# Packed 64x32 inverse in the levels of a triangular solve

### What does this kernel compute?

```python
def wkv_scan(r, decay, k, v, kk, a, state0):
    def step(S, inp):
        r_t, w_t, k_t, v_t, kk_t, a_t = inp
        sa = jnp.einsum('bhij,bhj->bhi', S, -kk_t)
        S = (S * w_t[:, :, None, :] + sa[..., None] * (kk_t * a_t)[:, :, None, :]
             + v_t[..., None] * k_t[:, :, None, :])
        y = jnp.einsum('bhij,bhj->bhi', S, r_t)
        return S, y
```

### Which lines change?

Up to blocks of 32 the inverse is block-diagonal. The new code holds its two 32x32 diagonal blocks side by side as 64x32 per unit (`y_blk`, `z_blk`) and multiplies by these in all levels; the masks of the first four levels spread `W` to 64x64 again. In the last level `off` (the off-diagonal block, cut out of the gram matrix, with a block of zeros ahead) and `w_low` take the place of `bm` and the masked `w_mat`. ScalarE now copies `Q` to `z_blk` and, for the second chunk, across; VectorE transposes `z_blk` to `y_blk`, for which the next level's `W` waits. Before the last level `z_blk` is spread to `z_mat`, and the last copy fills its upper right block only.

```diff
+            out["near_p"] = np.concatenate([same & (s < t) & (s // BLK == t // BLK), same & (s <= t)], 1)
...
@@ ScalarE: back
-                    wait(act, z_ready, LP * t + l)
-                    nc.scalar.activation(y_mat[u][:].rearrange("p (n m) l -> p n (m l)", n=NCH), ps_q, ACT.Copy).then_inc(y_ready, 1)
-                    act.wait_ge(y_ready, (LP - 1) * t + l + 1)
+                    nc.scalar.activation(by_banks(z_blk[u]), ps_z, ACT.Copy).then_inc(z_copied, 1)
+                    act.wait_ge(z_copied, (LP - 1) * t + l + 1)
                     for g in range(2):
-                        last = nc.scalar.activation(y_cross[half(1 - g)], y_mat[u][half(g), units_of(CROSSED), :], ACT.Copy)
-                    last.then_inc(y_crossed, 1)
-                l = LEVELS[mode] - 1
-                yield LEVEL_AT * l + 3.2
-                act.wait_ge(q_written, LP * t + l + 1)
-                nc.scalar.activation(z_mat[u][:].rearrange("p (n m) l -> p n (m l)", n=NCH), ps_q, ACT.Copy).then_inc(z_ready, 1)
+                        last = nc.scalar.activation(crossed_z(t)[half(1 - g)], z_blk[u][half(g), units_of(CROSSED)], ACT.Copy)
+                    last.then_inc(z_ready, 1)
+                if mode == "p":
+                    l = LEVELS[mode] - 1
+                    yield LEVEL_AT * l + 3.2
+                    act.wait_ge(q_written, LP * t + l + 1)
+                    need(act, t, "z_spread")
+                    for g in range(2):
+                        rows = slice(g * HD, g * HD + BLK)
+                        last = nc.scalar.activation(z_mat[u][rows, :, BLK:].rearrange("p (n m) l -> p n m l", n=NCH),
+                                                    ps_z[rows].rearrange("p n (m l) -> p n m l", m=PAIRS), ACT.Copy)
+                    last.then_inc(z_ready, 1)
...
@@ VectorE: front
+                    if split:
+                        wait(dve, w_written, LP * t)
+                        dve.wait_ge(head_sums_ready, 1)
+                        last = nc.vector.tensor_scalar(off[:, (1 + n * PAIRS) * BLK:(1 + (n + 1) * PAIRS) * BLK].rearrange("p (c l) -> p c l", c=PAIRS),
+                                                       c4(ps[:])[:, :, BLK:CH], const("upper"), None, ALU.mult)
...
-                        wait(dve, u_written, 2 * (t - 1))
-                        nc.vector.tensor_tensor(z_mat[u][:], bm[u][:, :, 0, :], repeated(const("pairs"), UNITS), ALU.mult).then_inc(ready["z2"], 1)
+                        wait(dve, q_written, LP * (t - 1))
+                        nc.vector.tensor_tensor(z_blk[u], bm[u][:, :, 0, 0:BLK], bm[u][:, :, 0, BLK:CH], ALU.add).then_inc(ready["z1"], 1)
+                        need(dve, t, "z1")
+                        nc.vector.tensor_tensor(z_blk[u], z_blk[u], repeated(const("pairs"), UNITS), ALU.mult).then_inc(ready["z2"], 1)
...
@@ VectorE: back
-                    nc.vector.tensor_tensor(w_mat.rearrange("p (n m) l -> p n m l", n=NCH), ps_w.rearrange("p n (m l) -> p n m l", m=PAIRS),
-                                            level.rearrange("p (n m) l -> p n m l", n=NCH), ALU.mult).then_inc(w_ready, 1)
+                    if l < len(WIDTHS) - 1:
+                        for n in range(NCH):
+                            last = nc.vector.tensor_tensor(w_mat[:, units_of(n)].rearrange("p m (k l) -> p m k l", k=2), over_blocks(ps_w[:, n]),
+                                                           in_blocks(const("levels")[:, l * CH:(l + 1) * CH], PAIRS), ALU.mult)
+                        last.then_inc(w_ready, 1)
+                    else:
+                        nc.vector.tensor_scalar(w_low[:, 0:UNITS * BLK].rearrange("p (n w) -> p n w", n=NCH), ps_w, const("lower"), None,
+                                                ALU.mult).then_inc(w_ready, 1)
                     if l < L - 1:
+                        yield LEVEL_AT * l + 3.3
+                        dve.wait_ge(z_copied, (LP - 1) * t + l + 1)
+                        nc.vector.transpose(y_blk[u].rearrange("p m l -> p (m l)"), z_blk[u].rearrange("p m l -> p (m l)")).then_inc(y_ready, 1)
+                    if l == len(WIDTHS) - 2:
                         yield LEVEL_AT * l + 4
-                        dve.wait_ge(y_ready, (LP - 1) * t + l + 1)
-                        nc.vector.transpose(z_mat[u][:, units_of(1 - CROSSED), :].rearrange("p m l -> p (m l)"),
-                                            y_mat[u][:, units_of(1 - CROSSED), :].rearrange("p m l -> p (m l)"))
-                        dve.wait_ge(y_crossed, (LP - 1) * t + l + 1)
-                        nc.vector.transpose(crossed_z(t).rearrange("p m l -> p (m l)"),
-                                            y_cross.rearrange("p m l -> p (m l)")).then_inc(z_ready, 1)
+                        wait(dve, u_written, 2 * (t - 1))
+                        nc.vector.tensor_tensor(z_mat[u].rearrange("p m (k l) -> p m k l", k=2), over_blocks(z_blk[u].rearrange("p m l -> p (m l)")),
+                                                in_blocks(const("block"), UNITS), ALU.mult).then_inc(ready["z_spread"], 1)
...
@@ TensorE: back
                             for g in range(2):
-                                last = nc.tensor.matmul(ps_level[half(side(n, g)), level_cols(n, c)], bm[u][half(g), unit(n, c), 0, :],
-                                                        y_mat[u][half(g), unit(n, c), :], start=True, stop=True)
+                                k = unit(n, c)
+                                a = bm[u][half(g), k, 0, :] if l < len(WIDTHS) - 1 else off[half(g), k * BLK:(k + 2) * BLK]
+                                last = nc.tensor.matmul(ps_level[half(side(n, g)), level_cols(n, 0, c)], a, y_blk[u][half(g), k, :], start=True, stop=True)
...
-                                z, w = crossed_z(t)[at, c, :] if n == CROSSED else z_mat[u][at, unit(n, c), :], w_mat[at, unit(n, c), :]
-                                q_cols = level_cols(n, PAIRS + c)
-                                last = nc.tensor.matmul(ps_level[half(g), q_cols], z if l < L - 1 else w, w if l < L - 1 else z, start=True, stop=True)
+                                k = unit(n, c)
+                                w = w_mat[at, k, :] if l < len(WIDTHS) - 1 else w_low[at, k * BLK:(k + 2) * BLK]
+                                z = crossed_z(t)[at, c, :] if n == CROSSED else z_blk[u][at, k, :]
+                                last = nc.tensor.matmul(ps_level[half(g), level_cols(n, 1, c)], w, z, start=True, stop=True)
```

More of the change, by code:

```diff
@@ L806 @@
 WIDTHS = (4, 8, 16, 32, 64)
+BLK = 32
 def shape_constants():
@@ L819, in shape_constants @@
            "stream_cols": np.broadcast_to((np.arange(NS // 2)[:, None] == t // SL).reshape(1, -1), (P, NS // 2 * HD)),
-           "eye": s == t, "pairs": (s // 2 == t // 2) & (s <= t)}
+           "eye": s == t, "pairs": ((s % BLK // 2 == t // 2) & (s % BLK <= t))[:, 0:BLK], "upper": s < BLK, "lower": s >= BLK,
+           "block": s // BLK == t // BLK}
     for mode, size in (("p", CH), ("s", SL)):
@@ L823, in shape_constants @@
         out[f"gram_{mode}"] = np.concatenate([same & (s < t), same & (s <= t)], 1)
+        if mode == "p":
+            out["near_p"] = np.concatenate([same & (s < t) & (s // BLK == t // BLK), same & (s <= t)], 1)
         out[f"run_{mode}"] = np.broadcast_to(np.arange(PAIRS * P)[None, :] % size != 0, (P, PAIRS * P))
     out["levels"] = np.concatenate([(s // w == t // w) & (s % w >= w // 2) & (t % w < w // 2) | (s == t)
-                                    for w in WIDTHS], 1)
+                                    for w in WIDTHS[:-1]], 1)
     return {k: np.ascontiguousarray(v, np.float32) for k, v in out.items()}
@@ L1291, in rwkv_phase @@
         bonus = sb2("bonus", [P, UNITS])
-        z_mat, y_mat = ([sb(n, [P, UNITS, CH])[:], second(3, i, 2).rearrange("p (m l) -> p m l", m=UNITS)]
-                        for i, n in enumerate(("z_mat", "y_mat")))
+        z_mat, yz = ([sb(n, [P, UNITS, CH])[:], second(3, i, 2).rearrange("p (m l) -> p m l", m=UNITS)]
+                     for i, n in enumerate(("z_mat", "yz")))
+        y_blk, z_blk = ([x.rearrange("p m l -> p (m l)")[:, i * UNITS * BLK:(i + 1) * UNITS * BLK].rearrange("p (m l) -> p m l", m=UNITS) for x in yz]
+                        for i in range(2))
+        z_cross = [at(f"z_cross{i}", [P, PAIRS, BLK], AT_XS1 + XS_TILES * P + PW + P + i * PAIRS * BLK)[:] for i in range(2)]
         w_mat = w_temp[:].rearrange("p (m l) -> p m l", m=UNITS)
-        z_cross, y_cross = at("z_cross", [P, PAIRS, CH], AT_XS1 + XS_TILES * P + PW + P)[:], at("y_cross", [P, PAIRS, CH], AT_SPARE - PAIRS * CH)[:]
+        w_low = w_temp[:]
+        off = at("off", [P, (1 + UNITS) * BLK], AT_SPARE - (1 + UNITS) * BLK)
         rhs, u_tok = sb("rhs", [P, UNITS, HD]), sb("u_tok", [P, UNITS, HD])
@@ L1332, in rwkv_phase, with level_cols, by_banks, crossed_z @@
         level_banks = ps_level[:].rearrange("p (n k w) -> p n k w", n=NCH, k=2)
-        ps_w, ps_q = level_banks[:, :, 0, :], level_banks[:, :, 1, :]
```

(54 more changed lines are left out.)

### Where does the old version spend its time?

The page is one execution under the profiler, slowest core; times in us unless marked ns, Lnnn a source line. Parts: engine busy times, 40 slices in busy tenths (PEclk is TensorE's granted clock), DMA queues, the critical chain, the costliest instruction groups (busy, mean ns, idle before and its releaser), DMA issues. The chain is left out here.

```text
span 1640.3 us, 46809 instructions
## 1 busy us (share of the span) xinstructions
PE 1591.8 (97%) x20218; PEld 1301.9 (79%) x20218; DVE 806.8 (49%) x1153; ACT 879.3 (54%) x1833; POOL 498.8 (30%) x354
## 2 busy tenths in 40 slices
PE   8999999999999899999998999999999997999999
PEld 7788888888888788899986777777777876777787
DVE  4344544454445531121226677667677677544432
ACT  6466566656665631222237777777777776224320
POOL 1423221222121012221223456455556456400000
PEclk9999999999999999999999999999999999999999
DMA  6323211122113543433353232232232236286652
GB/s 244 88 82 94 70 51 61 55 73 61 60 43 116 196 134 123 135 105 106 114 174 125 70 93 79 73 93 69 83 87 89 81 97 206 70 318 225 206 173 77
DMA packets 136302, 184.43 MB, mean 112 GB/s; under 512 B 59153, under 2 KB 88337, under 8 KB 135842
## 3 DMA queue, kind: packets, MB, share of 16 engines
q1 hardware_dynamic: 129186, 170.83, 32.3%
q10 hardware_dynamic: 6912, 10.62, 1.8%
HBM read 122.42 MB, written 59.55 MB: 111 GB/s over the span
## 5 line engine op out<-in xcount | busy, mean ns | idle before, releaser
L681 PE MATMUL a_ps_proj<-a_w_hi,a_x_hi 128*128 128x512 f32 x384 | 157.6, 410 | 2.5 <-ACT a_qk L431 1.4
L681 PE MATMUL a_ps_proj<-a_w_hi,a_x_lo 128*128 128x512 f32 x384 | 151.6, 395 | 0.0
L681 PE MATMUL a_ps_proj<-a_w_lo,a_x_hi 128*128 128x512 f32 x384 | 151.1, 393 | 0.0
L584 DVE SCALAR_TENSOR_TENSOR a_stage<-a_ps_s,a_new_bias 128x256 f32<-128x256 f32 x64 | 27.2, 425 | 241.5 <-PE a_ps_s L708 235.8
L2529 PE MATMUL r_ps_gate<-gate_w_hi,gate_x_hi 128*128 128x512 f32 x272 | 119.2, 438 | 5.2 <-PEq L66 3.4
L1187 DVE SCALAR_TENSOR_TENSOR j_out<-j_ps,j_rest,j_part 128x512 f32<-128x512 f32 (+2 forms) x45 | 29.0, 644 | 184.0 <-ACT j_last_cols L1131 139.1
L2529 PE MATMUL r_ps_gate<-gate_w_lo,gate_x_hi 128*128 128x512 f32 x272 | 111.6, 410 | 0.0
L360 POOL TENSOR_TENSOR a_xT<-a_xT,a_row 128x1024 f32<-128x1024 f32 x17 | 40.4, 2374 | 228.2 <-DMA a_row<-scratch_rstd 220.0
L469 ACT ACTIVATE a_stage<-a_stage,a_small 128x640 f32<-128x640 f32 (+4 forms) x128 | 95.8, 751 | 1.5 <-DVE a_small L592 1.5
L1061 POOL TENSOR_TENSOR j_v_prev<-j_v_prev,shift_x 128x512 f32<-128x512 f32 x17 | 22.2, 1307 | 228.3 <-DMA j_v_prev<-scratch_v_raw 216.7
L1129 ACT ACTIVATE j_part<-j_last_cols,j_shift_in 128x1 f32<-128x1 f32 x45 | 13.2, 294 | 141.7 <-PE j_ps L1220 141.7
(11 more groups left out here) (414 smaller groups left out, 4677.6 us busy)
## 6 DMA issues: line engine op xcount, KB each, us to landing
a_xT<-in_x_T SPq DMA_DIRECT2D x17, 512.0 KB, 3.4
scratch_xT<-a_xT SPq DMA_DIRECT2D x17, 512.0 KB, 2.6
raw<-scratch_xT SPq DMA_DIRECT2D x17, 512.0 KB, 4.8
scratch_gates<-r_gate_out SPq DMA_DIRECT2D x34, 256.0 KB, 2.4
z_gate<-scratch_gates SPq DMA_DIRECT2D x17, 512.0 KB, 4.6
a_x<-in_x_prompt SPq DMA_DIRECT2D x16, 512.0 KB, 3.6
o_x<-in_x_prompt SPq DMA_DIRECT2D x14, 512.0 KB, 4.9
out_y_prompt<-o_y SPq DMA_DIRECT2D x14, 512.0 KB, 2.9
```

The source lines that it names most:

```text
L584: nc.vector.scalar_tensor_tensor(out=out[:, :, OLD:WIN], in0=ps_new, scalar=SCALE, in1=new_bias[:, 2 * c:2 * c + 2, :], op0=ALU.mult, op1= ...
L681: mm = nc.tensor.matmul(ps_proj[:], a[n % 2][:, k, :], w[:, k, g * AW:(g + 1) * AW], start=(k == 0 and i == 0), stop=(k == KT - 1 and i == 2))
```

### What were the times without the change?

| | before |
|---|---|
| runs, us | 1639.38, 1639.85, 1644.26 |
| median, us | 1639.85 |
| profiled execution: span, us | 1640.3 |
| TensorE matmul busy | 1591.8 us (97%) |
| TensorE weight load busy | 1301.9 us (79%) |
| VectorE busy | 806.8 us (49%) |
| ScalarE busy | 879.3 us (54%) |
| GpSimd busy | 498.8 us (30%) |

### What was expected?

The prediction took TensorE as the bound (busy 30.70 us of a 31 us stretch). Products counted 0 us, waits and masks +0.4 us for each of 16 tiles: 1639.9 + 6 = 1646 us, between 1630 and 1660.

### Did it help?

Run time went up by 1.6%.

| | before | after |
|---|---|---|
| median, us (before: the three runs above and one more) | 1641.32 (1639.38 to 1644.26, 4 runs) | 1666.57 (1664.2 to 1674.97, 4 runs) |
| ratio after/before | | 1.0158, 95% interval 1.0133 to 1.0184 |
| profiled execution: span, us | 1640.3 | 1663.8 |
| TensorE matmul busy | 1591.8 us | 1591.1 us |
| VectorE busy | 806.8 us | 821.9 us |

What follows compares the result with a forecast made beforehand.

Steps and rivals of the forecast that it cites:

- Fewer columns give back nothing: Level products on TensorE: moving side falls from 64 to 32 columns, weight side holds the pace, so 0 us change.
- The strongest way to the other side: Level products: 320 instructions a tile at 5 ns less, 26 us over 16 tiles, about 1620 us; faster by over 0.3%: chance 0.25.
- The turning enters the chain: Levels: VectorE's turning (0.43 us) now stands between ScalarE's copy and products; in the last level TensorE waits about 1 us.
- 0.4 us of it comes back at the last mask: Last level: of the wait 0.4 us returns, as the second turning goes (0.40) and the mask shrinks from 0.65 to 0.4.
- Two masks for one, +0.15 us each: Masks of the other levels become two operations, about +0.15 us each, partly hidden by gate products.
- +0.4 us for each of 16 tiles: Sum of the effects in a tile, taken over 16 tiles: 6 us slower in all.

### Why the prediction had the direction and missed the size

The forecast was 1646 us, slower by 6, between 1630 and 1660; measured were 1666.57 us against 1641.32, slower by 25. The main cause is a wait that the forecast did not look for. The first inverse of a tile is now made by two dependent VectorE operations (sum of two halves, then mask) instead of one; the second falls beside an unrelated GpSimd operation and is drawn out from 0.43 to 1.43 us, and in 13 of the 16 prompt tiles TensorE waits about 1.15 us for what follows (in the tile of the streams 4.3 us instead of 2.05). In two tiles where the second operation was not drawn out, TensorE did not wait. With GpSimd's operation held back until the second is done the ratio to the kernel before fell from 1.0158 to 1.0068, 15 of the 25 us. The second cause is the order on VectorE in the last level: with the turning moved up and the spreading moved behind the last mask, the ratio fell on to 0.9994, the other 10 us or so. GpSimd is in this one too: the decay of the state, behind which the turning stood, takes 1.49 us there and 0.42 us where no GpSimd operation runs beside it, and the spreading 1.39 us instead of 0.65. That is read from the rows; GpSimd was not held back at that place.

- **Fewer columns give back nothing: right, within a hair.** The step priced 16 products of 32 columns on 64x64 weights as those of 64, since instructions with 2 columns went no faster than those with 64 on two quadrants (28 and 27 ns each). Measured, a batch of 32 instructions went from 0.69 to 0.67 us, and TensorE's busy time over the kernel from 1591.8 to 1591.1 us. The strongest way to the other side, 5 ns less for each instruction and 1620 us, did not come about. The Trainium skill, "TensorE: Matmul & The Clock Gate", section "LDWEIGHTS (loading the stationary operand)", makes the time of a weight load depend on the weights' columns alone; an estimate by its formula is 53 ns for 64. The pace in the trace agrees: 28 ns an instruction over two quadrants are 56 ns between two instructions of one. The row of a single weight load is longer, 0.14 us, and overlaps those of its neighbours, so it is the pace that bears this out and not the length of a load.
- **The turning enters the chain: right where it was looked for, without effect elsewhere.** For the last level the forecast had VectorE busy with the decay of the state and a TensorE wait of about 1 us; measured 0.74 us. In the first three turnings the distances from `Q` to `W` changed from 2.00, 1.99 and 1.42 to 1.98, 1.95 and 1.65 us: gate products lie between, and the ScalarE copy became shorter (0.38 for 0.60 us) by about half of what the turning (0.43 us) adds. In the tile read, TensorE did not wait ahead of these three.
- **0.4 us of it comes back at the last mask: wrong.** From `W` to `Q` it took 1.75 us before and 1.72 after. The mask did shrink (0.47 us), but the diff puts the spreading to 64x64 ahead of it, 1.39 us on VectorE, which the forecast had not costed. So the last level alone cost 0.71 us a tile, 11 us over 16 tiles, more than the 0.4 us that the forecast had for all of the tile. It is a double bound: with the turning alone moved up, the wait appeared behind the mask and the kernel stayed at 1.0161 of the kernel before.
- **Two masks for one, +0.15 us each: too high.** The two overlap and take 0.76 us together against 0.69; no level became longer by it.
- **The failed step is the sum, "+0.4 us for each of 16 tiles".** It is too small even by the forecast's own terms: about 1 us of wait less 0.4 is 0.6 us, and four levels at up to 0.15 us bring it to 1.2 at most, which is 1650 to 1659 us; nothing is named that would take 0.2 us off. And it counted the levels only and left out the front of the tile, where the diff makes one operation into two and adds a cut at the gram matrices. There, from the last level of one tile to the first of the next, 1.06 us a tile were lost (mean, 13.91 to 14.97 us), and the additional wait in the tile of the streams. The rows for it were in the trace before: the mask that ended at 1040.95, and GpSimd's split that began at 1040.84 and lasted 2.52 us. Measured per tile: 1.41 us, from 30.67 to 32.08.

What stays open: the additional cut (0.34 us, twice a tile) makes TensorE wait 5.7 us in all for a PSUM bank, once in each tile, and it was not taken away by itself. With all three changes of order (GpSimd's split held back, the last turning moved up, the spreading moved behind the last mask) these waits are still there (5.8 us) and the median is that of the kernel before. In the profiled execution of that kernel a tile takes 30.84 us against 30.67 before: the five levels are shorter (16.57 for 16.76 us) and the way from the last level to the next first is longer (14.28 for 13.91 us). That execution was the slowest of its ten (1647.78 us), so whether the packed form gains something elsewhere that makes up for the cut is not shown.

### What carries over to other kernels?

Where one engine bounds a finely ordered kernel, half the data in its instructions is worth nothing until a row shows that their length depends on it; what the new layout adds between the instructions (one more dependent operation, one more in front of a mask) is paid in full wherever the slack was already used. For each operation added on VectorE, look in the timeline at what GpSimd does at that moment, not only at the operation's usual length; and when an operation has two lengths in one trace (here 0.42 and 1.49 us), look at what ran beside the longer one before moving anything behind it. And when moving an operation brings nothing, look whether the wait reappeared one step later before taking its cost for nothing.

### What did the runs show of the hardware?

A VectorE operation with both inputs in SBUF, started while a GpSimd operation with two SBUF inputs ran, lasted until a little after the end of that: 0.43 us became 1.43 beside the first of two splits of about 1.3 us, and 2.59 and 2.44 us beside splits of 5.89 us for two; a 0.69 us operation became 1.68. The operations of 128x256 ended 0.28 us after GpSimd's (1401.76 and 1401.48; 1056.74 and 1056.46), the spreading to 128x512 ended 0.55 us after (1058.42 and 1057.87). GpSimd's splits grew far less (2.52 to 2.68, and 2.96 us, for two). Operations with a single tensor to read kept their length beside GpSimd: the turning 0.43 us, the last level's mask 0.48 us. Once GpSimd waited, both VectorE operations took 0.42 us in the same kernel. The Trainium skill, "SBUF — State Buffer", section "Who interferes with whom", says that a VectorE instruction with two SBUF inputs contends with a GpSimd instruction that reads SBUF, and that the later of the two is blocked until the first is through. The trace agrees, for the second operation began 0.13 us after the split; in the kernel before, the mask that had begun ahead of the split kept its 0.69 us.

Between the first levels of the last prompt tile and of the tile of the streams the mean granted clock was 0.99 before and 0.92 after, in 35.1 and 40.5 us. TensorE's waits ahead of the last level and of the streams' first level grew by 3.5 us there (0.7 to 2.1, and 2.05 to 4.3), and its busy time for the same work from 29.2 to 31.6 us, so an estimate of the clock's share of the 5.4 us is about 2. In stretches of 5 us, after and then before:

```profile
1375.00:1380.00 5.00, 1.75 (x44) 1.08 (x42) 5.00 (x6) 3.36 (x7) 4.66 (x3) 0.91 0.39 123
1380.00:1385.00 5.00, 5.00 (x71) 3.83 (x72) 5.00 (x5) 2.01 (x4) 4.92 (x3) 0.50 0.04 7
```

```profile
1360.00:1365.00 5.00, 2.60 (x70) 1.78 (x69) 4.57 (x6) 3.50 (x7) 4.00 (x3) 1.00 0.50 164
1365.00:1370.00 5.00, 4.89 (x177) 3.89 (x179) 5.00 (x5) 3.17 (x5) 4.92 (x3) 1.00 0.24 55
```

After a stretch with TensorE busy for 1.75 us the clock stood at 0.50, which is 1.2 of 2.4 GHz; after one with 2.60 us it stayed at 1.00. The longer waits of the changed kernel are not needed for that: with all three changes of order the clock was 0.50 as well, after a stretch with 2.97 us busy, and 0.90 over 35.6 us.
